# Scatter pieces between the up product, its transposes and the down step, and the first expert block's up product ahead of the second gather

## The chip, the cores and the metric

The kernel runs on one core of a Trainium2 chip. The metric is the device time of one execution in microseconds (us). The kernel before took 2055.28 us, the median of three runs (2052.61 to 2057.0). The engines named below are PE (TensorE, the matrix products), DVE (VectorE), ACT (ScalarE), POOL (GpSimd) and SP (SyncE, which issues the weight loads here). PEld is TensorE's loading of stationary operands.

## The reference, cut to what matters

Two decoder layers run over 256 prompt tokens and 32 sample tokens, all in float32. Each layer has attention and a feed-forward part; the second layer's feed-forward part is a mixture of 8 experts of which each token takes two. The change touches only that part:

```python
def moe_swiglu(x, w_router, we_gate, we_up, we_down):
    logits = jnp.einsum('btd,de->bte', x, w_router).astype(jnp.float32)
    top_val, top_idx = lax.top_k(logits, TOP_K)              # TOP_K = 2
    top_w = jax.nn.softmax(top_val, axis=-1)
    gates = jnp.sum(top_w[..., None] * jax.nn.one_hot(top_idx, N_EXPERTS, dtype=jnp.float32), axis=-2)
    out = jnp.zeros_like(x)
    for e in range(N_EXPERTS):                               # 8
        out = out + gates[..., e:e + 1] * swiglu(x, we_gate[e], we_up[e], we_down[e])
    return out                    # swiglu: (silu(x @ wg) * (x @ wu)) @ wd, 1024 -> 3584 -> 1024
```

## The kernel before, in words

The kernel walks through layer 0 (projections, attention, output product, dense feed-forward part), then layer 1 up to its router, and then the expert stage, which takes the span from about 976 us to its end.

**Blocks and steps.** The tokens of an expert are gathered into blocks of 64 rows. There are 12 fixed blocks, numbered 0 to 11. The experts, ordered by how many tokens they have, get 2, 3, 2, 1, 1, 1, 1, 1 blocks. The 3584 hidden columns of an expert are seven chunks of 512 and are done in four passes, three of two chunks and a last one of one chunk. One pass of one expert is a step, and there are 32 steps, 0 to 31. They are interleaved: a pass of an expert with several blocks stands among passes of experts with one block. A step has one block ("single"), two or three.

**What a step is made of**, for each of its blocks, in the tuple form of the table MOE_ORDER: `("G", step, block)` is the gate product and `("U", step, block)` the up product, each 16 matmuls that PE does in pairs on two halves of its columns (the same line, L1212; in a last pass with 256 columns, "half-width"). Between them ACT takes the exponential (L1473) and DVE makes the sigmoid and the product with the gate (L1847 to L1849); behind U, DVE multiplies (L1872) into `hid`. `("T", step, block)` is four transposes of `hid` (L1203) into a PSUM bank, which ACT copies out (L1480). `("D", step, block)` is the down product (L1223), and behind an expert's last pass ACT copies the block's rows to one of three buffers (L1486), called y below.

**Blocks come in and go out.** For each block DVE makes a selection matrix (`pick`, L1769), PE multiplies it with the tokens (`gather`, L1190) and transposes it (L1197), and after a copy by ACT the gathered rows are transposed (`turn`, L1203). A finished block goes back by three scatter pieces, `("scatter", block, t)` for the token tiles t = 0, 1, 2 (128, 128 and 32 rows). A piece is two matmuls, one for each half of the 1024 columns (L1230; the trace records each matmul twice), and DVE adds both results to the sum over experts (L1881).

**Two banks for all the small things.** T, gather, turn and scatter share PSUM banks 6 and 7 and take turns in them, one bank for each result (`PAIR_BANK` counts 1, 2, 1 and 2 results). `pair_bank(u)` waits until result u-2 has been taken out, by ACT, or by DVE for a scatter piece. A scatter piece asks for both of its banks before its first matmul:

```python
elif step[0] == "scatter":
    ...
    pe.wait_ge(y_copied, Y_AT[b] + 1)
    out = [pair_bank(u + h) for h in range(2)]
    for h in range(2):
        scatter_rows(out[h], pickT[b % 8], y_sb[Y_AT[b] % 3], t, h).then_inc(pb_full, 1)
```

**What sets the order.** `expert_order` (L299) writes MOE_ORDER out once, and PE, ACT and DVE all walk it in that order, each with its own part of each entry. `scattered` (L285) puts the scatter pieces in: it keeps a list of pieces that are ready and puts one behind each G, U or D.

**Weights.** Every chunk of gate, up or down weights is one DMA of 2 MB, issued by SP in the order of the steps into a ring of seven slots. A load waits until the last block of the step that used the slot seven loads earlier is through with it, so PE's progress decides when transfers may start.

**Spill blocks** (a loop of up to five, for experts with more tokens than their blocks hold) follow behind; they do not run with this input.

## Time and profile before

| | |
|---|---|
| median of 3 runs | 2055.28 us (2052.61 to 2057.0) |
| the profiled execution | 2056.99 us, of which the span is 2055.2 us |
| mean granted TensorE clock | 0.956 |
| PE busy | 1891.3 us, 92% of the span |
| PEld, DVE, ACT, POOL busy | 884.3, 675.5, 299.8, 45.0 us |
| expert stage, 976 to 2056 us | PE busy 999.59, DVE 294.89, ACT 78.75 us, DMA share 0.84, 316 GB/s |
| scatter matmuls' last sum | ends at 2034.87 us |

The span runs from the first to the last instruction; the execution's own time is a little longer. A timeline row gives the start of a run of like instructions, the time from its start to its end, the engine, the line, the operands, their number, and in brackets how long the engine was idle ahead of them and on what it waited. Ends of matmuls are modelled, so two neighbouring rows may overlap by up to 0.1 us, and the distance from one start to the next is the better measure. A DMA share above 0.95 means that the transfers run without a pause.

### The profile page before, as it was taken

Reading aid. Unit: us, or ns where it says so; the run is one execution under the profiler, and the core shown is the slowest. Engines: PE = TensorE matmul, PEld = TensorE weight load, DVE = VectorE, ACT = ScalarE, POOL = GpSimd, SP = SyncE. Lnnn points to the kernel's source line nnn. Section 1 sums busy time; section 2 is a strip of 40 time slices with the busy share of each in tenths; the row PEclk is TensorE's granted clock in tenths of the full one; section 3 lists DMA queues with packets and bytes.
Section 4 is the critical chain, followed back from the end, with each engine's and each line's share of the span. In section 5 each row is a group of like instructions: output and inputs, shape, how many; then the busy total and the mean of one; then the engine's idle time right before and its main releaser. Section 6 shows DMA issues by size and latency. Waiting matters only on the chain.

```text
span 2055.2 us, 23726 instructions
## 1 busy us (share of the span) xinstructions
PE 1891.3 (92%) x9458; PEld 884.3 (43%) x9458; DVE 675.5 (33%) x1057; ACT 299.8 (15%) x661; POOL 45.0 (2%) x88
## 2 busy tenths in 40 slices
PE   8998789999999998788899999999999999999993
PEld 4555335877435565234233333433333334333341
DVE  0155643434030255635322122341212223412225
ACT  0055231000000065130101000000001000000000
POOL 0020000000000010000000000000000000000000
PEclk9999889999999999787899999999999999999996
DMA  8497958999997497956489989996959599979970
GB/s 290 141 305 255 297 196 307 349 366 368 374 338 219 152 289 249 298 182 263 155 331 392 372 304 381 395 370 236 395 211 395 195 350 394 387 291 382 393 298 24
DMA packets 240562, 610.83 MB, mean 297 GB/s; under 512 B 13506, under 2 KB 16578, under 8 KB 237378
## 3 DMA queue, kind: packets, MB, share of 16 engines
q1 hardware_dynamic: 236482, 537.70, 72.7%
q0 software_dynamic: 3968, 71.57, 9.3%
q8 instruction: 78, 1.28, 0.3%
q14 instruction: 34, 0.28, 0.0%
HBM read 603.33 MB, written 72.74 MB: 329 GB/s over the span
## 4 chain that ended last, share of the span: by engine, by line
PE 82%; DVE 7%; DMA 5%; ACT 3%; issue 2%; SPq 1%; DVEq 0%; ACTq 0%
PE psum L1212 26%; PE psum L1223 13%; PE psum L1113 8%; PE psum L913 6%; PE psum L867 5%; PE psum L1144 4%; PE psum L915 3%; PE psum L1081 3%; PE psum L980 2%; DMA ring<-in_we_gate 2%; PE psum L1190 2%; PE psum L1230 2%; DMA ring<-in_we_down 2%; PE psum L1203 1%; PE psum L1036 1%
## 5 line engine op out<-in xcount | busy, mean ns | idle before, releaser
L1212 PE MATMUL psum<-ring,kv_or_h 128*64 128x512 f32 (+1 forms) x3072 | 591.7, 542 | 9.2 <-DMA ring<-in_we_gate 4.0
L1212 PEld LDWEIGHTS psum<-ring,kv_or_h 128*64 128x64 f32 x3072 | 225.5, 137 | 364.8 <-issue 336.4
L1223 PE MATMUL psum<-ring,kv_or_h 128*64 128x512 f32 x1344 | 299.8, 600 | 15.1 <-ACT kv_or_h L1480 12.1
L1847 DVE TENSOR_SCALAR q_or_o<-q_or_o 128x512 f32<-128x512 f32 (+1 forms) x48 | 18.9, 394 | 569.7 <-ACT q_or_o L1473 569.7
L1223 PEld LDWEIGHTS psum<-ring,kv_or_h 128*64 128x64 f32 x1344 | 94.9, 138 | 195.6 <-issue 174.8
L1113 PE MATMUL psum<-xT,ring 128*128 128x288 f32 (+2 forms) x768 | 174.2, 391 | 0.7 <-ACT xT L1321 0.7
L1113 PEld LDWEIGHTS psum<-xT,ring 128*128 128x128 f32 x768 | 140.0, 195 | 34.5 <-ACT xT L1321 1.0
L867 PE MATMUL psum<-ident,ring 128*128 128x128 f32 (+1 forms) x952 | 133.5, 288 | 19.9 <-ACT ring L1307 16.5
L1848 DVE RECIPROCAL q_or_o<-q_or_o 128x512 f32<-128x512 f32 (+1 forms) x48 | 141.7, 2953 | 1.7
L867 PEld LDWEIGHTS psum<-ident,ring 128*128 128x128 f32 (+1 forms) x952 | 106.9, 146 | 69.9 <-issue 37.6
L1307 ACT COPY ring<-psum 128x512 f32<-128x512 f32 (+1 forms) x240 | 122.4, 579 | 74.1 <-PE psum L867 73.8
L913 PE MATMUL psum<-ring,xT 128*128 128x512 f32 x256 | 116.8, 616 | 4.7 <-ACT xT L1321 4.7
L1473 ACT ACTIVATE q_or_o<-psum 128x512 f32<-128x512 f32 (+1 forms) x48 | 26.1, 544 | 427.5 <-PE psum L1212 427.5
L913 PEld LDWEIGHTS psum<-ring,xT 128*128 128x128 f32 x256 | 50.0, 198 | 67.7 <-issue 62.2
L1144 PE MATMUL psum<-ring,kv_or_h 128*128 128x512 f32 x176 | 78.2, 598 | 0.6 <-DVE kv_or_h L1741 0.6
L1881 DVE SCALAR_TENSOR_TENSOR o_or_acc<-psum,prompt_tab,o_or_acc 128x512 f32<-128x512 f32 (+1 forms) x72 | 50.5, 742 | 70.3 <-PE psum L1230 70.3
L1480 ACT COPY kv_or_h<-psum 128x512 f32<-128x512 f32 (+1 forms) x48 | 25.6, 533 | 324.8 <-PE psum L1203 324.7
L1872 DVE TENSOR_TENSOR xT<-xT,psum 128x512 f32<-128x512 f32 (+1 forms) x48 | 29.8, 621 | 127.5 <-PE psum L1212 127.5
L915 PE MATMUL psum<-xT,ring 128*128 128x288 f32 x256 | 62.7, 406 | 0.0
L1081 PE MATMUL psum<-ring,q_or_o 128*128 128x512 f32 x128 | 57.7, 607 | 0.0
L980 PE MATMUL psum<-ring 128*32 128x512 f32 (+1 forms) x512 | 57.2, 541 | 0.0
L915 PEld LDWEIGHTS psum<-xT,ring 128*128 128x128 f32 x256 | 48.6, 190 | 14.9 <-issue 1.9
(222 smaller groups left out, 1228.9 us busy)
## 6 DMA issues: line engine op xcount, KB each, us to landing
ring<-in_we_gate SPq DMA_DIRECT2D x56, 2048.0 KB, 15.5
ring<-in_we_up SPq DMA_DIRECT2D x56, 2048.0 KB, 16.7
ring<-in_we_down SPq DMA_DIRECT2D x56, 2048.0 KB, 18.0
ring<-in_cache_sb_k SPq DMA_DIRECT2D x128, 256.0 KB, 4.4
ring<-in_cache_sb_v SPq DMA_DIRECT2D x128, 256.0 KB, 4.2
out<-in_cache_swa_k POOLq DMA_DIRECT2D x16, 2040.0 KB, 11.5
out<-in_cache_swa_v POOLq DMA_DIRECT2D x16, 2040.0 KB, 12.5
ring<-in_w_in SPq DMA_DIRECT2D x12, 2048.0 KB, 20.4
```

What stands on the lines that cost most here:

```text
L867: last = pe.transpose(o, src, ident[0:src.shape[0], 0:src.shape[0]])
L913: last = pe.matmul(b, xTv[:, k, n * P:n * P + P], w[:, k, :], start=k == 0, stop=k == KD - 1)
L915: last = pe.matmul(b[:, 0:TOK], w[:, k, n * P:(n + 1) * P], xTv[:, k, :], start=k == 0, stop=k == KD - 1)
L980: last = pe.matmul(out, A["qblk"][g][:, m, a, s, :], keys, start=s == 0, stop=s == GSEQ - 1)
L1081: last = pe.matmul(b, qT[:, k, t * P:t * P + P], w[:, k, :], start=k == 0, stop=k == KD - 1)
L1113: last = pe.matmul(bank(2 + 2 * (f % 2) + a)[:, cols], w[:, k, j * P:(j + 1) * P], xTv[:, k, cols], start=k == 0, stop=k == KD - 1)
L1144: last = pe.matmul(bank(2 + 2 * t + h)[0:ROWS[t], :], hT[:, f, t * P:t * P + ROWS[t]], w[:, f % FPC, h * CH:(h + 1) * CH], start=f == 0, s ...
L1212: last = pe.matmul(b[BT * h:BT * h + BT, 0:width], x[:, k % FPC, k // FPC, :], moving, start=k == 0, stop=k == KD - 1)
L1223: last = pe.matmul(b[BT * h:BT * h + BT, :], hT_of[:, j, half, :], f[:, h * CH:(h + 1) * CH], start=first and half == 0 and j == 0, stop=f ...
L1307: act.copy(dst, src(tp(u))).then_inc(tp_free, 1)
L1848: steps.did(v.reciprocal(r, r))
L1881: v.scalar_tensor_tensor(acc, bank(6 + u % 2)[0:ROWS[t], :], gate_of[0:ROWS[t], t, b:b + 1], acc, ALU.mult, ALU.add).then_inc(added, 1)
```

## The change

Two functions that write the order out are changed; no instruction is added or removed. `scattered` keeps the pieces for other places: one between the last up product and the transposes or between two transposes, one between transposes and the down product behind them, two behind each product of the last step, and one behind each G, U or D only while more than six are ready. `expert_order` puts the first block's up product right behind its gate product, ahead of the selection, gather and turn of block 1.

```diff
 def scattered(steps):
 
     out, ready, fresh = [], [], []
-    for step in steps:
-        out.append(step)
-        if step[0] in ("G", "U", "D"):
-            out += ready[:1]
-            ready = ready[1:] + fresh
-            fresh = []
-        if step[0] == "D" and MOE_STEPS[step[1]][2] == STAGES - 1:
-            fresh = [("scatter", step[2], t) for t in range(T)]
+    end = len(MOE_STEPS) - 1
+    for here, following in zip(steps, steps[1:] + [None]):
+        out.append(here)
+        if here[0] in ("G", "U", "D"):
+            ready, fresh = ready + fresh, []
+        if here[0] == "D" and MOE_STEPS[here[1]][2] == STAGES - 1:
+            fresh = [("scatter", here[2], t) for t in range(T)]
+        before_turn = here[0] in ("U", "T") and following and following[0] == "T"
+        n = 2 if here[0] in ("G", "U", "D") and here[1] == end else int(before_turn or (here[0] == "T" and following[0] == "D"))
+        if len(ready) > 6:
+            n = max(n, int(here[0] in ("G", "U", "D")))
+        out += ready[:n]
+        ready = ready[n:]
     return out + ready + fresh
...
     for at, (_, pos, p) in enumerate(MOE_STEPS):
         mine = blocks_of(pos)
+        if at == 0:
+            steps += [("G", at, mine[0]), ("U", at, mine[0])] + after_first[at]
         for x, b in enumerate(mine):
-            steps.append(("G", at, b))
-            if x == 0:
+            if at or x:
+                steps.append(("G", at, b))
+            if at and x == 0:
                 steps += after_first[at]
         for x, b in enumerate(mine):
-            steps.append(("U", at, b))
+            if at or x:
+                steps.append(("U", at, b))
```

Nine lines more stand ahead of the engines' code, so a line of the kernel before has a number higher by 9 after (L1212 becomes L1221, L1230 becomes L1239).

**Place 1: PE at the start of the expert stage.** L1190/L1199 is a gather, L1197/L1206 turns the selection, L1203/L1212 turns rows, L1212/L1221 are gate and up products (16 matmuls each). Before:

```order
L1212 MATMUL psum<-ring,kv_or_h 64x512 x16
L1190 MATMUL psum<-x_tok,kv_or_h 64x512 x6
L1197 MATMUL psum<-ident,kv_or_h 128x128 x2
L1197 MATMUL psum<-ident,kv_or_h 128x32
L1203 MATMUL psum<-ident,xT 128x128 x4
L1212 MATMUL psum<-ring,kv_or_h 64x512 x48
```

After, the same stretch:

```order
L1221 MATMUL psum<-ring,kv_or_h 64x512 x32
L1199 MATMUL psum<-x_tok,kv_or_h 64x512 x6
L1206 MATMUL psum<-ident,kv_or_h 128x128 x2
L1206 MATMUL psum<-ident,kv_or_h 128x32
L1212 MATMUL psum<-ident,xT 128x128 x4
L1221 MATMUL psum<-ring,kv_or_h 64x512 x32
```

Sixteen matmuls, the first block's up product, have moved from behind the gather and turn of block 1 to ahead of them.

**Place 2: PE in step 12, which has three blocks.** L1230/L1239 is a scatter piece, L1203/L1212 transposes, L1223/L1232 down products. Before, from the first gate product:

```order
L1212 MATMUL psum<-ring,kv_or_h 64x512 x32
L1230 MATMUL psum<-q_or_o,sb_probT 128x512 x2
L1212 MATMUL psum<-ring,kv_or_h 64x512 x16
L1230 MATMUL psum<-q_or_o,sb_probT 128x512 x2
L1212 MATMUL psum<-ring,kv_or_h 64x512 x16
L1230 MATMUL psum<-q_or_o,sb_probT 32x512 x2
L1212 MATMUL psum<-ring,kv_or_h 64x512 x16
L1203 MATMUL psum<-ident,xT 128x128 x4
L1212 MATMUL psum<-ring,kv_or_h 64x512 x16
L1203 MATMUL psum<-ident,xT 128x128 x4
L1223 MATMUL psum<-ring,kv_or_h 64x512 x16
L1203 MATMUL psum<-ident,xT 128x128 x4
```

After:

```order
L1221 MATMUL psum<-ring,kv_or_h 64x512 x80
L1239 MATMUL psum<-extra,sb_probT 128x512 x2
L1212 MATMUL psum<-ident,xT 128x128 x4
L1221 MATMUL psum<-ring,kv_or_h 64x512 x16
L1239 MATMUL psum<-extra,sb_probT 32x512 x2
L1212 MATMUL psum<-ident,xT 128x128 x4
L1239 MATMUL psum<-q_or_o,sb_probT 128x512 x2
L1232 MATMUL psum<-ring,kv_or_h 64x512 x16
L1212 MATMUL psum<-ident,xT 128x128 x4
L1239 MATMUL psum<-q_or_o,sb_probT 128x512 x2
L1232 MATMUL psum<-ring,kv_or_h 64x512 x32
```

The pieces no longer stand between products; two stand ahead of transposes and two between transposes and a down product. They belong to blocks 1 and 3 (in the order before, only block 3 was left by then).

**Place 3: PE in the last step and behind it.** Before, from its gate product:

```order
L1212 MATMUL psum<-ring,kv_or_h 64x256 x16
L1230 MATMUL psum<-q_or_o,sb_probT 128x512 x2
L1212 MATMUL psum<-ring,kv_or_h 64x256 x16
L1230 MATMUL psum<-q_or_o,sb_probT 128x512 x2
L1203 MATMUL psum<-ident,xT 128x128 x2
L1223 MATMUL psum<-ring,kv_or_h 64x512 x8
L1230 MATMUL psum<-q_or_o,sb_probT 32x512 x2
L1230 MATMUL psum<-q_or_o,sb_probT 128x512 x4
L1230 MATMUL psum<-q_or_o,sb_probT 32x512 x2
L1230 MATMUL psum<-extra,sb_probT 128x512 x4
L1230 MATMUL psum<-extra,sb_probT 32x512 x2
```

After:

```order
L1221 MATMUL psum<-ring,kv_or_h 64x256 x16
L1239 MATMUL psum<-q_or_o,sb_probT 128x512 x4
L1221 MATMUL psum<-ring,kv_or_h 64x256 x16
L1239 MATMUL psum<-q_or_o,sb_probT 32x512 x2
L1239 MATMUL psum<-q_or_o,sb_probT 128x512 x2
L1212 MATMUL psum<-ident,xT 128x128 x2
L1239 MATMUL psum<-q_or_o,sb_probT 128x512 x2
L1232 MATMUL psum<-ring,kv_or_h 64x512 x8
L1239 MATMUL psum<-q_or_o,sb_probT 32x512 x2
L1239 MATMUL psum<-extra,sb_probT 128x512 x4
L1239 MATMUL psum<-extra,sb_probT 32x512 x2
```

Four pieces, not seven, follow the last down product; five stand ahead of it where two did.

**All the places.** 27 of the 36 scatter pieces stand ahead of the last step. In the order before, each group of pieces follows a finished block: three in step 6, six in steps 10 and 11, three in step 12, three in step 18, and twelve in steps 22 to 24; of these, the one that meets a last up product stands ahead of a transpose. In the order after they are:

| steps | behind G, U or D | between last U and T | between two T | between T and D |
|---|---|---|---|---|
| 6, 7 | | 6 (two blocks), 7 | | 6 |
| 10, 11 | | 10, 11 | | 10, 11 |
| 12, 13 | | 12 (twice), 13 | | 12 (twice) |
| 18 | | 18 (twice) | | 18 |
| 22 to 26 | 22, 24 | 22, 23, 24, 25, 26 | 24 | 22, 23, 24, 25 |

## Rows read from the trace of the kernel before

**Rows 1.** The page's part 4: shares of the chain that ended last, by engine.

```profile
PE 82%; DVE 7%; DMA 5%; ACT 3%; issue 2%; SPq 1%; DVEq 0%; ACTq 0%
```

**Rows 2.** Windows: us, busy of PE, PEld, DVE, ACT, POOL, clock, DMA share, GB/s.

```profile
1226.00:1236.00 10.00, 9.33 (x46) 3.20 (x44) 0.00 (x0) 0.59 (x1) 0.00 (x0) 1.00 0.12 40
1326.00:1336.00 10.00, 10.00 (x66) 4.24 (x64) 2.83 (x4) 0.38 (x1) 0.00 (x0) 1.00 1.04 398
1406.00:1416.00 10.00, 10.00 (x48) 3.30 (x46) 0.00 (x0) 0.00 (x0) 0.00 (x0) 1.00 0.06 24
```

**Rows 3.** Timeline of PE from 978 (start, us, engine, line, tiles, idle before).

```profile
978.16 8.78 PE L1212 MATMUL psum<-ring,kv_or_h 128*64 128x512 f32 x32 [0.68 <-ACT kv_or_h L1466]
992.86 4.38 PE L1190 MATMUL psum<-x_tok,kv_or_h 128*64 128x512 f32 x12 [5.91 <-DVE kv_or_h L1769]
999.32 22.44 PE L1212 MATMUL psum<-ring,kv_or_h 128*64 128x512 f32 x96 [0.67 <-ACT kv_or_h L1466]
1021.69 0.66 PE L1203 MATMUL psum<-ident,xT 128*128 128x128 f32 x4
```

**Rows 4.** Timeline of DVE in the same stretch.

```profile
991.54 0.69 DVE L1849 TENSOR_TENSOR xT<-q_or_o,psum 128x512 f32<-128x512 f32 x1
992.14 0.66 DVE L1769 TENSOR_SCALAR kv_or_h<-prompt_tab 128x128 f32<-128x128 f32 x3
```

**Rows 5.** Timeline of PE: transposes and down products with no scatter piece ahead.

```profile
1272.13 0.66 PE L1203 MATMUL psum<-ident,xT 128*128 128x128 f32 x4 [0.79 <-DVE xT L1872]
1386.88 0.66 PE L1203 MATMUL psum<-ident,xT 128*128 128x128 f32 x4
1402.67 13.95 PE L1223 MATMUL psum<-ring,kv_or_h 128*64 128x512 f32 x64
1572.61 0.44 PE L1203 MATMUL psum<-ident,xT 128*128 128x128 f32 x2 [0.52 <-DVE xT L1872]
```

**Rows 6.** Timeline of PE: scatter piece, transposes and down product in step 10.

```profile
1318.84 1.13 PE L1230 MATMUL psum<-q_or_o,sb_probT 64*128 64x512 f32 x4
1320.96 0.63 PE L1203 MATMUL psum<-ident,xT 128*128 128x128 f32 x4 [1.00 <-DVE o_or_acc L1881]
1322.32 7.09 PE L1223 MATMUL psum<-ring,kv_or_h 128*64 128x512 f32 x32 [0.73 <-ACT kv_or_h L1480]
```

**Rows 7.** Timeline of PE: first products of steps 12 and second of 14.

```profile
1348.84 13.95 PE L1212 MATMUL psum<-ring,kv_or_h 128*64 128x512 f32 x64 [2.57 <-DMA ring<-in_we_gate]
1447.56 7.09 PE L1212 MATMUL psum<-ring,kv_or_h 128*64 128x512 f32 x32 [1.07 <-DMA ring<-in_we_up]
```

**Rows 8.** Timeline of PE in the last step and behind it.

```profile
2001.90 1.13 PE L1230 MATMUL psum<-q_or_o,sb_probT 64*128 64x512 f32 x4
2002.96 3.67 PE L1212 MATMUL psum<-ring,kv_or_h 128*64 128x256 f32 x32
2009.62 3.65 PE L1223 MATMUL psum<-ring,kv_or_h 128*64 128x512 f32 x16 [0.52 <-ACT kv_or_h L1480]
2018.65 1.13 PE L1230 MATMUL psum<-q_or_o,sb_probT 64*128 64x512 f32 x4 [1.63 <-DVE o_or_acc L1881]
2027.77 2.08 PE L1230 MATMUL psum<-extra,sb_probT 64*128 64x512 f32 x4 [1.63 <-DVE o_or_acc L1881]
```

**Rows 9.** Timeline of DVE there: the sums of scatter pieces.

```profile
2004.96 1.40 DVE L1881 SCALAR_TENSOR_TENSOR o_or_acc<-psum,prompt_tab,o_or_acc 128x512 f32<-128x512 f32 x2
2033.47 1.40 DVE L1881 SCALAR_TENSOR_TENSOR o_or_acc<-psum,prompt_tab,o_or_acc 32x512 f32<-32x512 f32 x2 [2.14 <-PE psum L1230]
```

**Rows 10.** Timeline of PE: gather and down product of step 14.

```profile
1454.45 2.92 PE L1190 MATMUL psum<-x_tok,kv_or_h 128*64 128x512 f32 x12
1459.50 8.78 PE L1223 MATMUL psum<-ring,kv_or_h 128*64 128x512 f32 x32 [0.73 <-ACT kv_or_h L1480]
```

**Rows 11.** Windows: in that down product, and among the last scatter pieces.

```profile
1460.00:1464.00 4.00, 4.00 (x14) 1.25 (x12) 0.00 (x0) 0.00 (x0) 0.00 (x0) 0.57 1.05 386
2024.00:2028.00 4.00, 2.30 (x6) 0.79 (x8) 1.41 (x2) 0.00 (x0) 0.00 (x0) 0.50 0.00 0
```

## The prediction

> **What bounds the kernel now.** I read the chain of waits first: 82% of it is PE [rows 1], so what counts is what PE does between two starts. Then windows of 10 us over the expert stage, for the DMA share. The reader is to see two kinds of stretch. Behind a step with two or three blocks the transfers stand still, since every ring slot is full (share 0.12 at 1226, 0.06 at 1406), and PE alone sets the time; in a run of single-block steps they never stop (1.04 at 1326) and set the pace in the end [rows 2]. The place where they do is seen in the timeline of PE: step 12's first product waits 2.57 us for gate weights, and step 14's up product 1.07 us for its own [rows 7]. A load is issued when a slot is free, so such a run is timed from the end of the last down product of the step with several blocks before it: what PE loses or gains behind that point and ahead of the wait is swallowed, what it loses ahead of that point is passed on whole. Last I read the rows around transposes and scatter pieces, since the whole change is in them.
>
> **What a scatter piece costs, by its place.** Behind a product it is plain work: PE goes on 1.06 us after it started, from 2001.90 to 2002.96 [rows 8]. Everything else follows from the two shared banks.
> - Between the last U and T. The transposes need a bank that the piece fills and DVE has to empty. The trace has this already: piece at 1318.84, transposes at 1320.96 after 1.00 us idle on DVE's sum, so 2.12 us from the end of U [rows 6]. With no piece there, T of a single-block step starts 0.79 us after U and that of a half-width step 0.52 us after it (both wait for DVE's product); in a step with several blocks it waits for nothing [rows 5]. So the piece costs 2.12 - 0.79 = 1.33 us, 2.12 - 0.52 = 1.60 us, or all 2.12 us. It covers DVE's product, but brings a longer wait of its own.
> - Between T and D. The trace has no case, the code decides: a piece asks for both banks first, and one of them is T's own, free only when ACT has copied it. That is the wait of 0.73 us that D has anyway in a single-block step [rows 6], so the piece starts where D would have started and costs 1.06 us; nothing is covered. With several blocks D waits for nothing, as at 1402.67 [rows 5], because the copy it needs is old, while the piece needs the newest: 0.73 + 1.06 = 1.79 us. Bounds: 0.33 us if the first matmuls could run under the wait, 2.12 us if the wait were as long as behind U. I take 1.06 and 1.79.
> - Between two T: 0.73 + 2.12 = 2.85 us.
> All pieces are counted as 128 rows wide; those of 32 are a little cheaper, in both orders.
>
> **The sum over the 27 pieces ahead of the last step.**
> - Step 6. Before two plain and one ahead of T: 1.06 x 2 + 2.12 = 4.24. After one ahead of T and one ahead of D: 2.12 + 1.79 = 3.91. Change -0.33 us.
> - Steps 7 to 11. Before 7.17 us (four plain, 1.33, 1.60), after 6.38 (1.33 x 2, 1.60, 1.06 x 2). The run is paced by the transfers and step 12 waits 2.57 us at its end: nothing.
> - Step 12. Before 3 x 1.06 = 3.18, after 2 x 2.12 + 2 x 1.79 = 7.82: +4.64 us. The transfers stand still here, as the row at 1406 has it [rows 2], so the end of the step's last D moves, and all behind it.
> - Step 13. 1.33 us, of which the wait of 1.07 us in step 14 takes its part: +0.26 us.
> - Step 18. Before 3.18, after 2 x 2.12 + 1.79 = 6.03: +2.85 us.
> - Steps 22 to 26. Before eight plain, 1.33, 1.60 and 2.12, and one behind the D of the two-block step: 9 x 1.06 + 5.05 = 14.59. After: two plain 2.12, singles 1.33 + 1.60 + 1.33 = 4.26 ahead of T and 3 x 1.06 = 3.18 ahead of D, in step 24 three in a row 2.12 + 2.85 + 1.79 = 6.76, in step 26 one more 2.12; together 18.44, or +3.85 us. No product waits for weights there in the trace.
> Sum: -0.33 + 4.64 + 0.26 + 2.85 + 3.85 = +11.3 us. DVE, ACT and SP get no more work, and DVE is idle most of the stage.
>
> **The start.** Now PE ends the first gate product at 978.16 + 8.78 = 986.94 and starts the second gather at 992.86, 5.9 us later, because the selection stands on DVE behind the sigmoid of that product [rows 3]. After, the first up product (moved, not added) runs meanwhile, and DVE's multiply of it comes ahead of the selection. From the start of a like multiply to the gather are 992.86 - 991.54 = 1.32 us [rows 3, 4], and DVE starts within 0.1 us of the product's end: 1.4 us idle in place of 5.9, or -4.5 us. Behind the long pause PE is also slow: the gather takes 4.38 us where one elsewhere takes 2.92 [rows 3, 10], and the three products behind it 22.44 where two take 13.95 [rows 7], three 20.9. Both regained, the start gives -4.5 - 1.5 - 1.5 = -7.5 us. The gather and turn stay a loose stretch after which the clock may drop, so I take the first of the two: -6.0 us. The next loads depend on the second gate product, which ends at nearly the same time as before, and on the second up product, which ends earlier by all of it; so the gain is passed on.
>
> **The end.** Before, from the last gate product's end at 2001.90 to the end of the last sum at 2033.47 + 1.40 = 2034.87 are 33.0 us [rows 8, 9]. After: the first piece at 2001.90; the second waits until DVE has done both sums, which stand behind the sigmoid and end at 2004.96 + 1.40 = 2006.36, so it starts at 2006.5 and the up product only at 2007.6 (before: 2002.96). Up product 3.6 to 2011.2; piece; the next 2.76 later (a 1.13 us piece and 1.63 us of waiting, the row at 2018.65) at 2013.9; T at +2.12, 2016.0; piece at +0.93, 2016.9; D from 2018.0 to 2021.6; then four pieces at 2021.6, 2024.4, 2027.1 and 2029.9; last sum's end 2.6 later, 2032.5. That is -2.4 us with the clock full. Before, the last three pieces ran at half clock (granted 0.50 in the row at 2024 [rows 11]) and each took 2.08 + 1.63 = 3.71 us. If the same three do so again, the end is 2035.2, +0.3 us. If the clock drops inside the loose stretch before, the up and down products double as well, +7.5 us in all. Nearest to the row is that the drop comes late, since it came about 11 us after D's end before and the last piece now starts 8 us after it: I take -2.0 us.
>
> **The clock.** Step 14's down product, after gather and turn, took 8.78 us with a granted clock of 0.57 in its middle, though PE had at no point been idle for more than 0.73 us; such a product elsewhere takes 7.09 [rows 6, 10, 11]. One such drop costs 1.7 us. The new order makes four like stretches on the path (steps 22 to 25), the longest between step 24's last U and its D, 6.76 + 1.2 = 8.0 us of which PE works about 4.4. I take one drop: +1.7 us.
>
> Sum: 11.3 - 6.0 - 2.0 + 1.7 = +5.0 us on the profiled execution's 2056.99 us, which is 1.7 us above the median; put on the median, 2055.28 + 5.0 = 2060.3 us. Measurements of this kernel tell a change from none at about 0.2%, 4.1 us.
>
> **Rivals.**
> - The pieces hide the waits (faster). In it, T behind a piece starts 1.06 us after it, and a piece behind T starts at once: a piece costs 0.27 or 0.54 us ahead of T in a single step, 0.33 ahead of D, and 1.06 elsewhere. The 27 pieces then cost 18.0 us on the path and not 25.2: -7.2, and with start and end -15 us, 2040. It speaks against this that the row at 1320.96 shows the wait on DVE's sum at just such a place, and the double bank request for the rest. It decides from a scatter term below +3.9 us. Chance 0.09.
> - Gains as large as the losses: the clock stays high at the start and the end (-7.5, -2.4) and drops nowhere new, scatter term 9 to 11.3: -0.9 to +1.4, 2055.6. Most rows at places like the new ones show a full clock [rows 6]. Chance 0.26.
> - The clock drops often. Four to six drops, or one in the last step: +10 to +14, 2067. In the trace two of the four gathers ahead of a full-width single down product did it. The Trainium skill, "TensorE: Matmul & The Clock Gate", section "A second HAM failure mode: psum-queue depth-cycling", says that a PE which pauses briefly and often between groups of matmuls while it cycles through PSUM banks sees its clock go back and forth, without any long pause; the rows of step 14 agree with it, those of step 10 don't. Chance 0.15.
> - The start doesn't do what it says: the gather still waits some 5 us for DVE, or the up weights are late. Then +10, 2065. Against it: the transfers had stopped by then, all slots full. Chance 0.05.
> - The forecast, +1.5 to +8.5 us (2057 to 2064): 0.45.
>
> Faster by over 0.2% is the first rival and a little of the second: 0.11. Within 0.2%: the rest of the second and the lower third of the forecast, 0.37. Slower: 0.52. The range goes from -2.9 us (scatter term 7, -7.5, -2.4) to +12 us (11.3, start only -4.5, end +0.3, three drops 5.1): 2052.5 to 2067.5.
>
> **What would show it.** At the start: gather 1.4 us behind the first up product, at 2.9 us length. In step 12: 2.1 us from a last U to T, the piece behind T after 0.7 us of waiting on ACT, and the down product's end about 4.6 us further from the first gate product. In the last step: the up product 4.6 us later than before, four pieces behind D. Wrong I would be if T followed a piece at once, if step 12 no longer waited for weights, so that steps 7 to 11 counted, or if the windows showed half clock in steps 22 to 26.

## The result and the profile after

The changed kernel takes 2065.14 us, the median of ten runs (2056.83 to 2069.74), against 2056.52 us for ten runs of the kernel before. The ratio is 1.0036, with a 95% interval from 1.002 to 1.0053: slower, by 7 to 9 us. Its profiled execution took 2066.02 us with a span of 2064.2 us, 9.0 us more than the span before. The stage begins at the same time in both (978.01 and 978.16 us), so all of it lies in the expert stage.

The chain of the page, which answers to [rows 1]: PE and DVE have one per cent more each, DMA two less.

```profile
PE 83%; DVE 8%; DMA 3%; ACT 3%; issue 2%; SPq 1%; DVEq 0%; ACTq 0%
```

**The start.** PE's timeline of the changed kernel (start, length, engine, line, operands, idle time before), answering to [rows 3]:

```profile
978.01 15.65 PE L1221 MATMUL psum<-ring,kv_or_h 128*64 128x512 f32 x64 [0.68 <-ACT kv_or_h L1475]
995.03 2.94 PE L1199 MATMUL psum<-x_tok,kv_or_h 128*64 128x512 f32 x12 [1.37 <-DVE kv_or_h L1778]
1000.05 13.96 PE L1221 MATMUL psum<-ring,kv_or_h 128*64 128x512 f32 x64 [0.67 <-ACT kv_or_h L1475]
1013.94 0.66 PE L1212 MATMUL psum<-ident,xT 128*128 128x128 f32 x4
```

The gather waits 1.37 us, not 5.91, and takes 2.94 us, not 4.38. The transposes of the first block start 1013.94 - 978.01 = 35.93 us after the first gate product; before it was 43.53. That is 7.6 us gained.

**Step 12**, which has three blocks, answering to [rows 5 to 7]. The first row is the last piece of step 11, behind its half-width transposes. Then come the first five products of step 12 in one row, then pieces (L1239), transposes (L1212) and down products (L1232). The sixth product, the piece at 1384.84 and the last transposes are left out:

```profile
1332.31 1.13 PE L1239 MATMUL psum<-extra,sb_probT 64*128 64x512 f32 x4 [0.61 <-ACT kv_or_h L1489]
1340.65 34.55 PE L1221 MATMUL psum<-ring,kv_or_h 128*64 128x512 f32 x160 [1.93 <-DMA ring<-in_we_gate]
1375.14 1.13 PE L1239 MATMUL psum<-extra,sb_probT 64*128 64x512 f32 x4
1377.26 0.63 PE L1212 MATMUL psum<-ident,xT 128*128 128x128 f32 x4 [1.00 <-DVE o_or_acc L1890]
1386.88 0.63 PE L1212 MATMUL psum<-ident,xT 128*128 128x128 f32 x4 [0.99 <-DVE o_or_acc L1890]
1388.33 1.13 PE L1239 MATMUL psum<-q_or_o,sb_probT 64*128 64x512 f32 x4 [0.82 <-ACT kv_or_h L1489]
1389.38 7.09 PE L1232 MATMUL psum<-ring,kv_or_h 128*64 128x512 f32 x32
1397.83 1.13 PE L1239 MATMUL psum<-q_or_o,sb_probT 64*128 64x512 f32 x4 [0.77 <-ACT kv_or_h L1489]
1412.67 13.90 PE L1221 MATMUL psum<-ring,kv_or_h 128*64 128x512 f32 x64
```

The transposes behind a piece start 2.12 us and, behind the narrow piece at 1384.84, 2.04 us after it, having waited 1.0 us for DVE's sum. The pieces at 1388.33 and 1397.83 wait for ACT's copy of the transposes just ahead of them, 0.82 and 0.77 us; none of this was waited for before. Step 11's piece waited 0.61 us for the copy of a narrower result. From the first product of step 12 to that of step 13 it is 72.02 us.

**Step 24**, with three pieces in a row around two transposes:

```profile
1799.65 1.13 PE L1239 MATMUL psum<-q_or_o,past_bias 64*128 64x512 f32 x4
1801.78 0.63 PE L1212 MATMUL psum<-ident,xT 128*128 128x128 f32 x4 [1.00 <-DVE o_or_acc L1890]
1803.23 1.13 PE L1239 MATMUL psum<-q_or_o,past_bias 64*128 64x512 f32 x4 [0.82 <-ACT kv_or_h L1489]
1805.33 0.63 PE L1212 MATMUL psum<-ident,xT 128*128 128x128 f32 x4 [0.97 <-DVE o_or_acc L1890]
1806.78 1.05 PE L1239 MATMUL psum<-q_or_o,past_bias 64*32 64x512 f32 x4 [0.82 <-ACT kv_or_h L1489]
1807.76 13.95 PE L1232 MATMUL psum<-ring,kv_or_h 128*64 128x512 f32 x64
```

From the end of the last up product to the down product are 8.11 us, of which PE idles 3.61 and works 4.50.

**Where the time went.** Four landmarks more, of the kernel before (steps 13, 18, 19 and 27, each the first product):

```profile
1416.46 13.90 PE L1212 MATMUL psum<-ring,kv_or_h 128*64 128x512 f32 x64
1577.05 13.90 PE L1212 MATMUL psum<-ring,kv_or_h 128*64 128x512 f32 x64
1649.46 13.95 PE L1212 MATMUL psum<-ring,kv_or_h 128*64 128x512 f32 x64 [0.68 <-ACT kv_or_h L1466]
1887.76 13.90 PE L1212 MATMUL psum<-ring,kv_or_h 128*64 128x512 f32 x64
```

and of the changed one (steps 18, 19, the down product of step 20, step 27; step 13 is above):

```profile
1573.47 34.50 PE L1221 MATMUL psum<-ring,kv_or_h 128*64 128x512 f32 x160
1648.50 13.95 PE L1221 MATMUL psum<-ring,kv_or_h 128*64 128x512 f32 x64 [0.67 <-ACT kv_or_h L1475]
1688.59 8.75 PE L1232 MATMUL psum<-ring,kv_or_h 128*64 128x512 f32 x32 [1.69 <-DMA ring<-in_we_down]
1891.67 13.90 PE L1221 MATMUL psum<-ring,kv_or_h 128*64 128x512 f32 x64
```

Taken from the first gate product of the stage in each trace, the changed kernel is ahead or behind by:

| up to | before | after | after - before | change since the last line |
|---|---|---|---|---|
| first block's transposes | 43.53 | 35.93 | -7.60 | -7.60 |
| step 12, first product | 370.68 | 362.64 | -8.04 | -0.44 |
| step 13, first product | 438.30 | 434.66 | -3.64 | +4.40 |
| step 18, first product | 598.89 | 595.46 | -3.43 | +0.21 |
| step 19, first product | 671.30 | 670.49 | -0.81 | +2.62 |
| step 27, first product | 909.60 | 913.66 | +4.06 | +4.87 |
| end of the last gate product | 1023.74 | 1027.79 | +4.05 | -0.01 |
| last sum of a piece ends | 1056.71 | 1065.88 | +9.17 | +5.12 |

Of the 4.87 us, 1.66 are one down product at half clock (step 20, 8.75 us behind a wait for weights) and 0.25 a longer wait there; about 3.0 belong to the pieces of steps 22 to 26.

**The last step**, answering to [rows 8]:

```profile
2005.80 1.13 PE L1239 MATMUL psum<-q_or_o,sb_probT 64*128 64x512 f32 x4
2010.41 2.08 PE L1239 MATMUL psum<-q_or_o,sb_probT 64*128 64x512 f32 x4 [3.48 <-DVE o_or_acc L1890]
2012.42 5.54 PE L1221 MATMUL psum<-ring,kv_or_h 128*64 128x256 f32 x32
2023.69 2.08 PE L1239 MATMUL psum<-q_or_o,sb_probT 64*128 64x512 f32 x4 [0.61 <-ACT kv_or_h L1489]
2025.70 5.71 PE L1232 MATMUL psum<-ring,kv_or_h 128*64 128x512 f32 x16
2036.80 2.08 PE L1239 MATMUL psum<-extra,sb_probT 64*128 64x512 f32 x4 [1.63 <-DVE o_or_acc L1890]
```

The up product takes 5.54 us for 3.67, the down product 5.71 for 3.65, and four pieces about 2 for 1.1 (the one at 2040.50 isn't shown). The windows of that stretch (length, busy time of PE, PEld, DVE, ACT, POOL, granted clock, DMA) say why. The granted clock was near 0.5 in most of both products; between them it rose again, to 0.88 and 0.81 in the two windows from 2015 to 2025, which are not shown:

```profile
2005.00:2010.00 5.00, 1.93 (x13) 0.59 (x8) 3.53 (x5) 0.38 (x1) 0.00 (x0) 0.94 0.00 0
2010.00:2015.00 5.00, 4.59 (x16) 2.01 (x18) 1.67 (x3) 0.00 (x0) 0.00 (x0) 0.50 0.00 0
2025.00:2030.00 5.00, 5.00 (x14) 1.28 (x14) 1.41 (x2) 0.00 (x0) 0.00 (x0) 0.51 0.01 3
```

Of the first 5 us PE worked 1.93. From the last gate product's end at 2005.80 to the last sum, at 2042.49 + 1.40 = 2043.89, are 38.09 us against 32.97 before [rows 8, 9].

```profile
2042.49 1.40 DVE L1890 SCALAR_TENSOR_TENSOR o_or_acc<-psum,prompt_tab,o_or_acc 32x512 f32<-32x512 f32 x2 [2.13 <-PE psum L1239]
```

### The profile page after: what moved, and what is told of

It is laid out like the page before. It is cut to its first block, busy times and chain, and to the rows that moved or that the text cites. A ratio compares the mean times of both kernels' runs of the same rounds, so it can differ in the third digit from the quotient of the medians.

```text
span 2064.2 us, 23726 instructions
## 1 busy us (share of the span) xinstructions
PE 1895.4 (92%) x9458; PEld 885.7 (43%) x9458; DVE 676.3 (33%) x1057; ACT 300.0 (15%) x661; POOL 45.0 (2%) x88
## 4 chain that ended last, share of the span: by engine, by line
PE 83%; DVE 8%; DMA 3%; ACT 3%; issue 2%; SPq 1%; DVEq 0%; ACTq 0%
PE psum L1221 27%; PE psum L1232 14%; PE psum L1122 8%; PE psum L922 6%; PE psum L876 5%; PE psum L1153 4%; PE psum L924 3%; PE psum L1090 3%; PE psum L989 2%; DMA ring<-in_we_gate 2%; PE psum L1239 2%; PE psum L1199 2%; PE psum L1212 1%; PE psum L1045 1%; DMA ring<-in_we_down 1%
## 5 line engine op out<-in xcount | busy, mean ns | idle before, releaser
L1221 PE MATMUL psum<-ring,kv_or_h 128*64 128x512 f32 (+1 forms) x3072 | 589.1, 542 | 8.3 <-ACT kv_or_h L1475 3.4
L1221 PEld LDWEIGHTS psum<-ring,kv_or_h 128*64 128x64 f32 x3072 | 225.9, 138 | 361.9 <-issue 332.6
L1232 PE MATMUL psum<-ring,kv_or_h 128*64 128x512 f32 x1344 | 305.1, 609 | 10.8 <-ACT kv_or_h L1489 9.1
L1232 PEld LDWEIGHTS psum<-ring,kv_or_h 128*64 128x64 f32 x1344 | 95.6, 140 | 202.9 <-issue 187.9
L1122 PEld LDWEIGHTS psum<-xT,ring 128*128 128x128 f32 x768 | 140.0, 195 | 34.5 <-ACT xT L1330 1.0
L1212 PE MATMUL psum<-ident,xT 128*128 128x128 f32 x216 | 36.0, 285 | 23.8 <-DVE o_or_acc L1890 15.7
```

Source lines behind the costliest of these rows:

```text
L1122: last = pe.matmul(bank(2 + 2 * (f % 2) + a)[:, cols], w[:, k, j * P:(j + 1) * P], xTv[:, k, cols], start=k == 0, stop=k == KD - 1)
L1212: last = pe.transpose(b[:, j * P:(j + 1) * P], src[:, j * P:(j + 1) * P], ident[:, :])
L1221: last = pe.matmul(b[BT * h:BT * h + BT, 0:width], x[:, k % FPC, k // FPC, :], moving, start=k == 0, stop=k == KD - 1)
L1232: last = pe.matmul(b[BT * h:BT * h + BT, :], hT_of[:, j, half, :], f[:, h * CH:(h + 1) * CH], start=first and half == 0 and j == 0, stop=f ...
```

## The experiments

Each was run in turn with the kernel before on one chip: e1, e2, e3 and e7 on a first, e4, e5, e6 and e8 on a second, e9 to e11 on a third. The kernel before has medians of 2056.51, 2056.65 and 2057.30 us there. The changed kernel wasn't run again, so a difference to it, or between two chips, is one of medians alone and good to a few us. Runs of one kernel spread by 4 to 19 us, and the stage's first gate product starts anywhere from 969.9 to 982.4 us in the thirteen traces (two kernels, eleven experiments), whatever the order in the stage. So beside the medians I read the profiled execution from the stage's first gate product to the end of the last gate product ("to the last step"), and from there to the end of the last sum ("last step"). Before: 1023.7 and 33.0 us; changed: 1027.8 and 38.1 us.

**e1_up_first: the second part of the change alone** (against the kernel before).

```diff
+        if at == 0:
+            steps += [("G", at, mine[0]), ("U", at, mine[0])] + after_first[at]
```

> Only the second part of the change: the first block's up product ahead of the second gather; all scatter pieces where they were before. If the gain at the start (7.6 us to the first block's transposes in the trace of the changed kernel) is passed on to the end, this kernel is about 7.6 us faster than before, near 2049 us, with the last step as in the kernel before. Rival: the weight transfers, which follow the second gate product's end, swallow it, and it ends 0 to 2 us faster.

2050.16 us, ratio 0.9966 (0.9952 to 0.998). To the last step 1019.5 us, though the start's 7.6 would give 1016.1: its trace has three stretches at half clock that the kernel before has not (1.4 us in step 12's first two products, 1.7 us each in the down products of steps 20 and 22), and one less (1.6 us, step 16's down product). That is 3.3 us net. Last step 34.8 us, with five slow pieces for three. The gain of the start is passed on to the end; the transfers do not swallow it.

**e2_pieces_only: the first part alone** (against the kernel before; the core of `scattered`).

```diff
+        before_turn = here[0] in ("U", "T") and following and following[0] == "T"
+        n = 2 if here[0] in ("G", "U", "D") and here[1] == end else int(before_turn or (here[0] == "T" and following[0] == "D"))
+        if len(ready) > 6:
+            n = max(n, int(here[0] in ("G", "U", "D")))
```

> Only the first part: the scatter pieces at their new places, the start as before. If the parts add up, +16 us against before (about 11 us from the 27 pieces ahead of the last step, 5 us from the last step), near 2073 us. Rival: the two parts are not independent (both meet in the transfer-paced runs), and it is no slower than the changed kernel, +8 to +9 us. In the trace: 2.1 us from last U to T wherever a piece stands between, 0.8 us of waiting on ACT ahead of each piece behind T.

2075.88 us, ratio 1.0087 (1.0067 to 1.0108), 18 to 19 us slower. To the last step 1039.9 us, +16.1, of which about 5.7 are more half-clock stretches (among them the down product of step 24 and the piece ahead of it) and 10.4 the pieces; last step 36.7 us. Within the intervals the parts add up: -7 and +18 make +11, against +7 to +9 for both together. The part that was to fill waits is the whole loss.

**e3_last_step_as_before: the changed kernel with the old last step.**

```diff
-        n = 2 if here[0] in ("G", "U", "D") and here[1] == end else int(before_turn or (here[0] == "T" and following[0] == "D"))
+        n = int(here[0] != "T") if here[0] in ("G", "U", "T", "D") and here[1] == end else int(before_turn or (here[0] == "T" and following[0] == "D"))
```

> The changed kernel with only the last step (31) given back its old places: one piece behind G, U and D each, seven behind D. In the trace of the changed kernel the last step lost 5.1 us (from the end of G to the last piece 34.7 us against 29.6). If that is the last step's own doing, this kernel is about 5 us faster than the changed one and about 3 to 4 us slower than before, near 2060 us. Rival: the end's low clock comes from what ran before it or by chance, and this kernel is within 1.5 us of the changed one.

2062.86 us, ratio 1.0029 (1.0016 to 1.0041): 2.3 us faster than the changed kernel by the medians, 3.3 us in the last step by the traces (34.8 us, with five slow pieces where the kernel before, in the same order, had three). Up to the last step its trace is 1.4 us longer than the changed kernel's, since a piece and the down product of step 25 ran at half clock for a part (2.08 for 1.13 us, 7.76 for 7.09). The sign is the first theory's, the size less than expected.

**e7_filler_in_last_step: the changed kernel with idle products inside the waits.**

```diff
                     u = PB_AT[step]
+                    for _ in range({(9, 1): 3, (10, 0): 1, (11, 0): 1, (11, 1): 1, (11, 2): 1}.get((b, t), 0)):
+                        pe.matmul(bank(2), ident[:, :], x_tok[:, 0, 0:CH], start=True, stop=True)
```

> The changed kernel with idle products added in the last step: where PE waits ahead of a scatter piece it first multiplies the identity with 512 columns of x into a bank nobody reads (three times ahead of the second piece of block 9, once ahead of the first of block 10 and each of block 11; about 0.9 us each at full clock, inside waits of 3.5 and 1.6 us). If the last step lost its time to a clock at 1.2 GHz, its up and down products come back to 3.6 us each and the pieces to 1.1 us, and this kernel is 6 to 8 us faster than the changed one, near 2057 us. If it lost it to the waits on DVE's sums alone, nothing is won and it is 0 to 2 us slower than the changed one.

2057.98 us, ratio 1.0003 (0.9986 to 1.002), 7 us faster than the changed kernel though PE does more. Down product and last piece, and the windows (as above):

```profile
2020.85 3.65 PE L1232 MATMUL psum<-ring,kv_or_h 128*64 128x512 f32 x16
2032.64 1.05 PE L1239 MATMUL psum<-extra,sb_probT 64*32 64x512 f32 x4 [0.57 <-DVE o_or_acc L1892]
```

```profile
2002.00:2010.00 8.00, 7.29 (x40) 3.27 (x36) 3.79 (x5) 0.39 (x1) 0.00 (x0) 1.00 0.00 0
2010.00:2020.00 10.00, 7.83 (x49) 3.42 (x48) 4.63 (x7) 0.37 (x1) 0.00 (x0) 1.00 0.00 0
```

The clock stays at 1.00, the down product takes 3.65 us, the last step 30.5 us. That is what the prediction had written out for a full clock (30.6). The clock cost the new last step 7.6 us (38.1 to 30.5). The 2.5 us under the kernel before's 33.0 are no gain of the order, though: that order, too, has three pieces at half clock, and with idle products among them it takes 30.2 us (e8_plain_places_filler, below). At full clock the two last steps are alike.

**e4_bank_by_bank: the changed kernel, the banks asked for one by one.**

```diff
-                    out = [pair_bank(u + h) for h in range(2)]
                     for h in range(2):
-                        scatter_rows(out[h], pickT[b % 8], y_sb[Y_AT[b] % 3], t, h).then_inc(pb_full, 1)
+                        scatter_rows(pair_bank(u + h), pickT[b % 8], y_sb[Y_AT[b] % 3], t, h).then_inc(pb_full, 1)
```

> The changed kernel, but a scatter piece asks for its second bank only behind its first matmul pair. If the double request is what keeps a piece behind T from hiding the wait on ACT's copy, its first half now starts at once, and the whole piece costs about 1.7 us there in place of 1.9 (the two halves no longer run side by side, so little is won); between the last pieces, where both banks had to be empty, one bank is refilled while DVE empties the other: about 2.0 us a piece in place of 2.8 to 3.7. In all 3 to 5 us faster than the changed kernel, near 2061 us. Rival: the wait is really ACT's and DVE's own latency on one bank, the request's form does not matter, and it is within 1 us of the changed one.

2056.25 us, ratio 0.9983 (0.997 to 0.9997): about 9 us faster than the changed kernel, more than expected. The first five products of step 12, a piece behind transposes, the down product behind it, and two of the last pieces:

```profile
1339.39 36.03 PE L1221 MATMUL psum<-ring,kv_or_h 128*64 128x512 f32 x160 [4.00 <-DMA ring<-in_we_gate]
1387.76 1.82 PE L1239 MATMUL psum<-q_or_o,sb_probT 64*128 64x512 f32 x4
1389.51 7.09 PE L1232 MATMUL psum<-ring,kv_or_h 128*64 128x512 f32 x32
2026.67 1.69 PE L1239 MATMUL psum<-extra,sb_probT 64*128 64x512 f32 x4 [0.98 <-DVE o_or_acc L1889]
2028.77 1.69 PE L1239 MATMUL psum<-extra,sb_probT 64*128 64x512 f32 x4 [0.41 <-DVE o_or_acc L1889]
```

The first half does run under ACT's copy, but the piece now takes 1.75 us, since its halves, which use different rows of the array and ran side by side, follow each other: from the transposes at 1387.10 to the down product 2.41 us, against 2.50 in the changed kernel. So at such a place the form of the request is worth 0.1 us. Only in step 24, where a piece stands between two transposes, it is worth more: from the end of the last up product to the down product are 7.21 us, not 8.11. Up to the last step the trace is 1.8 us shorter: 0.9 from step 24, 1.6 from step 16's down product (7.09 us for 8.69), some 0.8 from the other places, less 1.5 us that step 12's first five products lost (36.03 us for 34.55, at half clock in part, behind the wait of 4.00 us).

The last pieces come every 2.1 us and not every 2.76 to 3.7, and the last step takes 30.8 us, -7.3. That is not the request alone. The down product took 4.22 us for 5.71 and the up product 5.21 for 5.54, and none of the last four pieces shows the half clock that cost two of them 0.9 us each in the changed kernel. About half of the 7.3 us is the clock (0.3 + 1.5 + 1.9).

The down product of step 14 was fast as well here (7.09 us for 8.78), but step 15 then waits for its gate weights:

```profile
1455.65 7.09 PE L1232 MATMUL psum<-ring,kv_or_h 128*64 128x512 f32 x32 [0.73 <-ACT kv_or_h L1488]
1464.86 34.55 PE L1221 MATMUL psum<-ring,kv_or_h 128*64 128x512 f32 x160 [1.54 <-DMA ring<-in_we_gate]
```

In the traces of the kernel before and of the changed one that down product is slow and no such wait follows. So step 14's drop costs some 0.1 us in the end (9.30 us from that down product to step 15's first product in the changed kernel, 9.21 here); the transfers take it up.

**e5_plain_places: pieces only where nothing behind them needs a bank.**

```diff
         if here[0] in ("G", "U", "D"):
-            ready, fresh = ready + fresh, []
+            n = int(here[1] == end or following[0] not in ("T", "gather", "turn"))
+            out += ready[:n]
+            ready = ready[n:] + fresh
+            fresh = []
```

This kernel does without the lines from `before_turn` on, which placed the pieces.

> The first block's up product ahead of the second gather, as in the changed kernel, but each piece only where PE does not have to wait for a bank behind it: behind a G, U or D that no T, gather or turn follows; the last step as before. If a piece costs 1.06 us at such a place and its neighbours nothing, the 27 pieces cost on the path 3.2 (step 6) + 5.3 (five in step 12) + 3.2 (step 18) + 12.7 (steps 22 to 26) = 24.4 us against 25.2 before, so this kernel is 0.8 us faster than the one with the up product alone: about 8 us faster than before, near 2048.5 us, and 16 us faster than the changed one. Rival: what the places cost in the changed kernel's trace is only shifted waiting (DVE and ACT are late in any order); then it is no faster than 2055 us.

2049.91 us, ratio 0.9959 (0.9943 to 0.9975), 15 us faster than the changed kernel, as expected. To the last step 1016.1 us, 7.6 less than before; last step 33.0, as before.

**e6_plain_bank_by_bank: the two together.**

```diff
+            n = int(here[1] == end or following[0] not in ("T", "gather", "turn"))
...
-                    out = [pair_bank(u + h) for h in range(2)]
+                        scatter_rows(pair_bank(u + h), pickT[b % 8], y_sb[Y_AT[b] % 3], t, h).then_inc(pb_full, 1)
```

> As e5_plain_places, and each piece asks for its banks one by one. Ahead of the last step the banks are empty, so nothing changes there; the seven pieces behind the last D take about 2.0 us in place of 2.8 (3.7 at half clock) each: 5 to 8 us faster than e5_plain_places, near 2042 us. Rival: PE needs both results' sums anyway, DVE's 1.4 us and the latencies set the pace: 0 to 1 us.

2042.53 us, ratio 0.9925 (0.9904 to 0.9946). It is 7.4 us under e5_plain_places by the medians, as expected, but the traces show 3.3 of them: last step 29.6 us for 33.0, and 1016.2 us to the last step for 1016.1. Two of its last pieces:

```profile
2002.76 1.69 PE L1236 MATMUL psum<-q_or_o,sb_probT 64*128 64x512 f32 x4 [0.98 <-DVE o_or_acc L1886]
2012.63 2.76 PE L1236 MATMUL psum<-extra,sb_probT 64*128 64x512 f32 x4 [0.22 <-DVE o_or_acc L1886]
```

At half clock (granted 0.50 from 2009.5 to 2015.5) such a piece takes 2.76 us, comes every 3.05 us, and PE hardly waits any more.

**e8_plain_places_filler: e5_plain_places with idle products among the last pieces.**

```diff
+                    for _ in range(int(b > 9)):
+                        pe.matmul(bank(2), ident[:, :], x_tok[:, 0, 0:CH], start=True, stop=True)
```

> As e5_plain_places, with one idle product (identity times 512 columns of x, into a bank nobody reads) ahead of each scatter piece of blocks 10 and 11 behind the last D. If these products keep the clock at 2.4 GHz, each of these pieces comes every 2.76 us: against the 3 to 5 slow pieces of the kernels without it 3 to 5 us faster than e5_plain_places, near 2044.5 us. Rival: the clock's drop there costs nothing since DVE's sums set the pace: no difference.

2045.57 us, ratio 0.9933 (0.9913 to 0.9954); last step 30.2 us for 33.0, with no slow piece; the last ones come every 2.7 us. By the medians it is 4.3 us under e5_plain_places, as expected, though the two intervals overlap.

**e9_mixed_places: e6_plain_bank_by_bank, but steps 7 to 11 as in the kernel before.**

```diff
-            n = int(here[1] == end or following[0] not in ("T", "gather", "turn"))
+            paced = 7 <= here[1] <= 11 or here[1] == end
+            n = int(paced or following[0] not in ("T", "gather", "turn"))
```

> As e6_plain_bank_by_bank (first up product early, pieces at places without a wait, banks asked for one by one), but in steps 7 to 11 the pieces stay where the kernel before had them, waits included, since the weights pace that run. If those steps' pieces are free, step 12 has three pieces and not five: 2 x 1.06 = 2.1 us faster than e6_plain_bank_by_bank, near 2040.5 us. Rival: the run of steps 7 to 11 is no longer paced by the transfers (the start gained 7.6 us), the pieces cost there what they cost elsewhere, and it is 0 to 1 us slower than e6_plain_bank_by_bank.

2045.59 us in ten runs from 2038.37 to 2057.02, ratio 0.9952 (0.9933 to 0.9972). To the last step 1016.0 us, against 1016.2 for e6_plain_bank_by_bank. Step 12 begins 362.3 and 362.1 us into the stage in the two, so steps 7 to 11 are paced by the transfers and pieces there are free, as supposed. That step 12 gained its 2.1 us doesn't show in the sum, since the down product of step 20 ran at half clock here (8.78 us for 7.09) and at full clock there, 1.7 us. The medians don't show it. Inconclusive.

**e10_filler_ahead_of_down: idle products while a single-block down product waits.**

```diff
+                    if len(blocks_of(MOE_STEPS[at][1])) == 1 and p < STAGES - 1:
+                        pe.matmul(bank(4 + GU_AT["G", at, b] % 2)[:, 0:256], ident[:, :], x_tok[:, 0, 0:256], start=True, stop=True)
                     pe.wait_ge(pb_act, PB_ACT["T", at, b] + 1)
```

> As e9_mixed_places, and in every single-block step of full width an idle product (identity times 256 columns of x, about 0.45 us, into a bank nobody reads) runs inside the 0.73 us in which the down product waits for ACT. If the clock falls in these steps because of the short waits, the down products of 8.7 us in steps 14, 16 and 20 come back to 7.1 us: 2 to 5 us faster than e9_mixed_places. If the loose stretch of gather and turn is what lets it fall, or chance, there is no difference, and if the idle product does not fit into the wait it is 0.1 to 0.5 us a step slower, 1 to 8 us in all.

2042.35 us, ratio 0.994 (0.9925 to 0.9956). The down product of step 14:

```profile
1449.61 7.09 PE L1230 MATMUL psum<-ring,kv_or_h 128*64 128x512 f32 x32 [0.30 <-ACT kv_or_h L1488]
```

7.09 us, and those of steps 16 and 20 as well. But they were as fast in e5_plain_places and e6_plain_bank_by_bank, which have no idle product, and its span to the last step is 1016.2 us, no shorter. Instead, step 15's first five products lost 1.7 us (34.55 us in the other traces), behind a wait for weights that is longer than in the other traces:

```profile
1459.63 36.25 PE L1219 MATMUL psum<-ring,kv_or_h 128*64 128x512 f32 x160 [2.35 <-DMA ring<-in_we_gate]
```

Its last step took 27.9 us for the 29.6 of e9_mixed_places, though the instructions there are the same: two traces of one order can differ by so much. The median is 3.2 us under that of e9_mixed_places, with intervals that overlap. Not shown to help.

**e11_small_filler_last: smaller idle products among the last pieces of e9_mixed_places.**

```diff
+                    if b > 9:
+                        pe.matmul(bank(2)[:, 0:192], ident[:, :], x_tok[:, 0, 0:192], start=True, stop=True)
```

> As e9_mixed_places, and ahead of each piece of blocks 10 and 11 behind the last D an idle product of 192 columns (about 0.33 us at full clock, inside the 0.41 us in which PE still waits for a bank there). If the wait is what lets the clock fall in the last pieces (3 us a piece at half clock, 2.1 us at full), they all come every 2.1 us and the kernel is 2 to 4 us faster than e9_mixed_places. Rival: the clock falls because these products fill only part of the array, waiting or not; then no gain, and up to 1 us lost.

2040.39 us, ratio 0.9923 (0.9909 to 0.9937), the lowest median, 5.2 us under e9_mixed_places. Last step 26.5 us for 29.6 of e9_mixed_places; one of its pieces:

```profile
2017.89 1.69 PE L1237 MATMUL psum<-extra,sb_probT 64*128 64x512 f32 x4
```

All pieces come every 2.1 us. To the last step it took 1013.7 us for 1016.0, in an order that is the same up to there; 1.3 us of it are step 12's first products, which ran at full clock here (13.95 us for 15.27). With the up product early, it beats both kernels: 17 us under the kernel before and, by the medians, 25 under the changed one.

## Why the prediction was right, and where not

It said +5.0 us and slower; measured are +7 to +9 us. By its own steps:

- **What bounds, and the paced run.** Right. Step 12 still waited 1.93 us for weights, and steps 7 to 11 moved the landmark by only 0.2 us.
- **A piece's price by its place.** Right to 0.12 us between products, transposes and down products. A piece ahead of transposes holds them for 2.12 us, and one behind them waits for ACT. The wait is 0.82 us for 0.73 in full-width steps, and in a half-width one (1332.31) 0.61 us. The price behind a product, taken as 1.06 us, was too low. A piece also breaks up the row of products: step 12's first five take 1375.14 - 1340.65 = 34.49 us in one piece, and in the kernel before 1386.88 - 1348.84 = 38.04 us [rows 5, 7] less 3.10 for the three scatter pieces among them, 34.94. That is 0.15 us more for each piece.
- **The sum over 27 pieces, +11.3 us.** Measured: step 12 +4.40 (forecast 4.64), step 13 +0.21 (0.26), step 18 +2.62 (2.85), steps 22 to 26 about +3.0 (3.85), all ahead of step 12 -0.4 (-0.33). Together +9.8, 1.5 less than forecast, most of it (0.9) in steps 22 to 26. There the order before has nine plain pieces and the new one two, so the 0.15 us that each costs above 1.06 makes the old order about 1 us dearer than the sum had it. e2_pieces_only, without the other part, has 10.4.
- **The start, -6.0 us.** Measured -7.6, the value written out for a full clock. Gather, turn and the next products ran at full clock.
- **The end, -2.0 us.** This step failed: +5.1 us, still inside its own bound of +7.5. The arithmetic of the waits held (e7_filler_in_last_step: 30.5 us for 30.6 forecast). But the -2.4 set a new order at full clock against an old one with three pieces at half clock; with both at full clock the old order takes 30.2 us (e8_plain_places_filler), so there was no gain in the order to be had. What fell was "nearest to the row is that the drop comes late": the row was one of pieces behind a down product, while in the new order the loose stretch begins with 3.48 us of waiting right behind the gate product, and the windows have the clock at 0.50 over much of the up product and at 0.51 over most of the down product. The idle products of e7_filler_in_last_step show that it was the clock.
- **The clock, +1.7 us.** The size came true by luck, the place didn't: no product of steps 22 to 25 was slow, but the down product of step 20 was, in a stretch that the change doesn't touch. It was slow in eight of the thirteen traces and fast in five, in kernels with and without the new places, so I count it as spread. The pieces' new places in steps 22 to 25 may still let it fall: of the five kernels that have them, e2_pieces_only lost time in the down products of steps 22 and 24 (8.67 us for 7.09, 15.72 for 13.95) and e3_last_step_as_before in that of step 25 (7.76), of the eight without them only e1_up_first, in step 22's (8.78). That isn't enough to decide. The prediction said that PE had at no point been idle for more than 0.73 us ahead of step 14's slow down product. That leaves out the 1.07 us that its up product had waited [rows 7]; in the changed kernel, without that wait, the down product was as slow (8.78 us).
- **The rivals.** That the pieces hide the waits is ruled out: each T behind a piece waited for its sum, and each piece behind T for ACT's copy. Of "the clock drops often", the drop in the last step is what came, though the total stayed under its +10 to +14.

The end came out 7.1 us worse than forecast, the start 1.6 and the pieces 1.5 us better. Those errors have nothing to do with each other, so it was in part luck that the forecast came nearer than its parts.

What stays open is when the clock falls in the long steps. The down product of step 14 was slow in six of the thirteen traces (with the orders of before and after, and others), which cost next to nothing in the end (e4_bank_by_bank), that of step 16 in five, and that of step 20 in eight, which cost 1.4 to 1.7 us each time. Step 12's first products, behind a wait for weights, lost some 1.3 to 1.7 us in eight of the thirteen as well: in none of the four with the shortest waits (1.74 to 2.02 us: the changed kernel, e3, e7 and e11), and in all of the nine with 2.05 to 4.28 us but the kernel before (2.57 us). No experiment set out to vary that wait, and none decided the down products. Open too is how much e11_small_filler_last owes to its idle products and how much to chance: e10_filler_ahead_of_down, without them in the last step, came to 27.9 us, 1.5 more.

## What to carry to other kernels

Ahead of filling a wait with work, ask what the filler takes besides time: these pieces took the two shared banks, so the transposes behind one waited 1.0 us for its sum, and a piece behind transposes waited 0.8 us for a copy that, in a step with several blocks, nobody else needed yet. The trace of the kernel before had a case of it (2.12 us from piece to transposes, where 0.79 or nothing was waited without it), and one such row priced the change. Put small work that shares a bank pair behind the big product that needs none of it, ask for its banks one at a time where it comes in a row, check a loose tail for its granted clock, and compare two orders of it at the same clock.

## What the runs showed of the hardware

- PE at half clock in a stretch where it was busy 4.59 of 5 us (changed kernel, 2010 to 2015, granted 0.50), behind 5 us in which it worked 1.93. Idle products of 0.9 us inside the waits kept it at 1.00 and made the last step 7.6 us shorter (38.1 to 30.5). The Trainium skill, "TensorE: Matmul & The Clock Gate", section "A second HAM failure mode: psum-queue depth-cycling", says of another kernel, in bf16, that short, frequent pauses between groups of matmuls made the clock go back and forth. Step 14's down product (8.78 us behind waits of 0.23 and 0.73 us in the changed kernel) agrees with it. The last step is no clean case of it, since its first drop stands behind a single wait of 3.48 us.
- Two matmuls of 64 rows each, on different halves of the rows and into different banks, take 1.06 us together when issued together (changed kernel), and 1.75 us when the second had to wait for its bank (e4_bank_by_bank). What the double request costs in waiting it all but gives back in running side by side, except where pieces stand close: between two transposes, and in a row of such pairs, where 2.76 us became 2.10.
- A scatter piece between two products costs 0.15 us more than its own 1.06, since five products in one row take 34.49 us and the same five with three pieces among them 34.94 (step 12, changed kernel and kernel before).
